# Other spacing and start addresses for the split-weight buffers in SBUF

## The diff under test

Three constants of the placement change, and `w_split` becomes a tensor with an axis for the buffer. The distance from one weight buffer to the next goes from 2080 to 2056 elements (8320 to 8224 bytes), the first buffer starts 8 elements (32 bytes) lower, and `hid_split` starts 48 elements (192 bytes) higher. `x_split` stays. The instructions, their order and their waits are the same.

```diff
 SPLIT = ("ffn0", "pw1", "pw2", "ffn1", "ffn2", "ffn3")
 HALF_BUFS = 4
-HALF_ROOM = SLOT + 32
+HALF_ROOM = SLOT + 8
...
         ROWS_AT = 15944
-        SPLIT_ROOM = (HALF_BUFS - 1) * HALF_ROOM + SLOT
-        LOW = ROWS_AT - HALF_BUFS * SLOT - 112
-        HID_AT = ROWS_AT + 2 * KD * T
+        LOW = ROWS_AT - HALF_BUFS * SLOT - 120
+        HID_AT = ROWS_AT + 2 * KD * T + 48
...
-        w_split = split_tensor("w_split", [P, SPLIT_ROOM], LOW)
+        w_split = split_tensor("w_split", [P, HALF_BUFS, HALF_ROOM], LOW)
         x_split = split_tensor("x_split", [P, 2, KD, T], ROWS_AT)
         hid_split = split_tensor("hid_split", [P, 2, 2, 2, T], HID_AT)
-        assert LOW + SPLIT_ROOM <= ROWS_AT and HID_AT + 8 * T <= ARENA
+        assert LOW + HALF_BUFS * HALF_ROOM <= ROWS_AT and HID_AT + 8 * T <= ARENA
...
         def half_part(n, o, part):
-            at = (HALF[n] + o) % HALF_BUFS * HALF_ROOM + part * D
-            return w_split[:, at:at + D].rearrange("p (k c) -> p k c", k=KD)
+            return w_split[:, (HALF[n] + o) % HALF_BUFS, part * D:part * D + D].rearrange("p (k c) -> p k c", k=KD)
```

## What the kernel has to compute

```python
def swiglu_ffn(h, w1, w3, w2):            # 1024 x 2816, 1024 x 2816, 2816 x 1024
    return (jax.nn.silu(h @ w1) * (h @ w3)) @ w2

def conv_module(h, w_pw1, w_dw, g_norm, w_pw2):
    u = h @ w_pw1
    ...
    return u @ w_pw2

for i in range(2):
    h = h + 0.5 * swiglu_ffn(rmsnorm(h, ffn_norm1[i]), ...)
    m = rmsnorm(h, mix_norm[i])
    h = h + (conv_module(m, ...) if i % 2 == 0 else mla(m, ...))
    h = h + 0.5 * swiglu_ffn(rmsnorm(h, ffn_norm2[i]), ...)
```

## Baseline

| what | value |
|---|---|
| time, median of 3 runs | 1743.0 us (1742.98 to 1744.41) |
| profiled execution | 1742.98 us, span 1741.2 us |
| PE busy | 1589.6 us (91%), 13,799 matmuls |
| DVE busy | 848.0 us (49%) |
| ACT busy | 678.3 us (39%) |
| DMA | 431.90 MB, 248 GB/s mean |
| matmuls on `w_split` | 6,912, from 12.3 to 988 us |

### Its profile

How to read it: one execution, slowest core, us unless ns; L and a number is a source line. 1 busy time by engine, 2 the same in 40 slices (tenths; PEclk the granted TensorE clock), 3 DMA queues, 4 the chain that set the end, 5 groups by cost and what they waited for, 6 DMA issues and landing times.

```text
span 1741.2 us, 31753 instructions
## 1 busy us (share of the span) xinstructions
PE 1589.6 (91%) x13799; PEld 1346.3 (77%) x13799; DVE 848.0 (49%) x1159; ACT 678.3 (39%) x904; POOL 0.2 (0%) x4
## 2 busy tenths in 40 slices
PE   8999999999999999999999999999998876766765
PEld 7999986999999999879999889897884422422422
DVE  6656695865676666766656567955220000000001
ACT  5444545644454445454444556667221100100101
POOL 0000000000000000000000000000000000000000
PEclk9999999999999999999999999999999978987988
DMA  9755479765546555535655433357759999999997
GB/s 293 255 193 193 145 208 305 236 197 191 197 146 217 193 193 167 202 122 175 212 193 169 145 97 121 99 165 275 269 212 408 426 427 427 425 429 426 426 426 319
DMA packets 193902, 431.90 MB, mean 248 GB/s; under 512 B 8387, under 2 KB 150901, under 8 KB 178708
## 3 DMA queue, kind: packets, MB, share of 16 engines
q1 hardware_dynamic: 193812, 430.58, 68.2%
HBM read 428.62 MB, written 1.93 MB: 247 GB/s over the span
## 4 chain that ended last, share of the span: by engine, by line
PE 56%; DMA 22%; DVE 6%; ACT 2%; issue 1%; another core or an unknown queue 0%; DVEq 0%; ACTq 0%
PE banks L809 10%; PE banks L811 10%; PE banks L810 10%; DMA arena<-in_w_exp_down 5%; DMA ring<-in_w_exp_gate 3%; DMA xn<-in_w_exp_up 3%; DMA h<-in_w_exp_down 3%; DMA squares<-in_w_exp_gate 3%; DMA arena<-in_w_exp_up 3%; DMA ring<-in_w_exp_up 2%; PE banks L1261 2%; PE banks L1263 2%; PE banks L1262 2%; PE banks L1406 2%; PE banks L1536 2%; PE banks L1440 2%
## 5 line engine op out<-in xcount | busy, mean ns | idle before, releaser
L809 PE MATMUL banks<-x_split,w_split 128*128 128x256 f32 x1600 | 447.0, 279 | 8.6 <-DVE w_split L2167 5.7
L2167 DVE TENSOR_TENSOR w_split<-ring,w_split 128x1024 fp32r<-128x1024 f32 x288 | 345.5, 1223 | 224.0 <-ACT w_split L1628 223.8
L810 PE MATMUL banks<-x_split,w_split 128*128 128x256 f32 x1600 | 442.8, 277 | 0.0
L811 PE MATMUL banks<-x_split,w_split 128*128 128x256 f32 x1600 | 442.8, 277 | 0.0
L1628 ACT ACTIVATE w_split<-ring 128x1024 fp32r<-128x1024 f32 x287 | 294.7, 1052 | 155.4 <-PE banks L811 149.3
L809 PEld LDWEIGHTS banks<-x_split,w_split 128*128 128x128 f32 x1600 | 301.2, 188 | 12.0 <-issue 6.3
L810 PEld LDWEIGHTS banks<-x_split,w_split 128*128 128x128 f32 x1600 | 301.2, 188 | 0.3
L811 PEld LDWEIGHTS banks<-x_split,w_split 128*128 128x128 f32 x1600 | 301.1, 188 | 0.0
L809 PE MATMUL banks<-hid_split,w_split 128*128 128x256 f32 x704 | 194.8, 277 | 1.8 <-DVE hid_split L2244 1.8
L811 PE MATMUL banks<-hid_split,w_split 128*128 128x256 f32 x704 | 194.4, 276 | 0.0
L810 PE MATMUL banks<-hid_split,w_split 128*128 128x256 f32 x704 | 194.4, 276 | 0.0
(11 more groups left out here) (484 smaller groups left out, 2295.6 us busy)
## 6 DMA issues: line engine op xcount, KB each, us to landing
ring<-in_ffn_w SPq DMA_DIRECT2D x131, 1024.0 KB, 5.3
arena<-in_w_exp_gate SPq DMA_DIRECT2D x13, 2048.0 KB, 45.3
ring<-in_w_mod SPq DMA_DIRECT2D x24, 1024.0 KB, 5.8
arena<-in_w_exp_down SPq DMA_DIRECT2D x12, 2048.0 KB, 45.0
arena<-in_w_exp_up SPq DMA_DIRECT2D x11, 2048.0 KB, 45.7
ring<-in_w_in SPq DMA_DIRECT2D x21, 1024.0 KB, 5.4
ring<-in_w_exp_down SPq DMA_DIRECT2D x9, 2048.0 KB, 44.2
ring<-in_w_exp_gate SPq DMA_DIRECT2D x7, 2048.0 KB, 46.0
```

What stands on the lines that cost most here:

```text
L809: mm(out_, hi, moving(0), start=start, stop=False, **kw)
L810: mm(out_, hi, moving(1), start=False, stop=False, **kw)
L811: return mm(out_, lo, moving(0), start=False, stop=stop, **kw)
L2167: ins = dve.tensor_tensor(half_part(n, o, 1), half_slot(n, o, columns), half_part(n, o, 0).bitcast(F32), ALU.subtract)
```

## Forecast, written ahead of the run

TensorE was taken to bound the stages changed: 0.75 of 6,912 matmuls slowing by 4.2 ns adds 21.8 us (29 us if all slow), all reaching the end. Expected 1762 us, range 1728 to 1773; chance of slower 0.55.

## Measured

Slower: a run takes 1.6% more time than it did.

The changed kernel takes 1769.6 us (median of 4 runs, 1767.81 to 1773.76) against 1743.0 us before: ratio 1.0156, 95% interval 1.0145 to 1.0169, so 26.6 us more. The profiled execution spans 1769.5 us, 28.3 us more.

A forecast was written before the change was run, and what follows sets the result against it.

The forecast's parts named there:

- its rule: Three-product matmuls on `w_split`: operand distance modulo 128 bytes sets spacing; only a distance of 64 keeps it fast.
- the stage is bound by TensorE: Stages with the 6,912 `w_split` matmuls: they start back to back, so all added time is on TensorE's path.
- the distance between the operands modulo 128 bytes matters: `w_split` matmuls: 113.3 ns at a distance of 64, 117.5 ns in another stage with both operands at 0.
- two placements: `w_split` at 0 with moving operands at 64, 113.3 ns; a stage with other buffers, both at 0, 117.5 ns.
- one weight buffer in four keeps the fast spacing with each moving operand: `w_split` matmuls: for each moving operand one buffer stays at 64; the three others may slow, 21.8 us.
- The size of the slow spacing: `w_split` matmuls: 4.2 ns more each on 0.75 of 6,912, 21.8 us; 29 us if all slow.
- a stage with other buffers: Same matmul form elsewhere: 20 steps from 1099.82 to 1102.17 us, 117.5 ns each, both operands supposedly at 0.
- the 29 us: Loss if all 6,912 `w_split` matmuls fall to the slower spacing.
- The rivals: Staggered phases avoiding more collisions, 1728.5 us (faster: 0.32); the address playing no part, no change (same: 0.13).
- staggered buffers collided less than equal ones: `w_split` matmuls: spacing falls 4.2 ns on about half, 14.5 us, so 1728.5 us; chance of faster 0.32.
- the address played no part: `w_split` matmuls: operand placement does not affect spacing, so nothing changes; chance of the same time 0.13.

## Looking back

### Why the prediction was right in its direction and mechanism, and where its rule was too simple

**The main cause.** The change executes the same instructions and slows TensorE itself. The spacing, which is the time from one matmul's start to the next, went on the split weights from 113.3 ns to between 117 and 120 ns on nine tenths of the halves (a half is the 24 matmuls on one weight buffer), because the weight buffers no longer lie where they did relative to the moving operands (`x_split`, and `hid_split` for the hidden activations). Distances are in bytes modulo 128, from the weights up to the moving operand. Three runs show it. With the four weight buffers moved as in the change (starts at 96, 0, 32 and 64 modulo 128 bytes) and the hidden activations left where they were, the kernel took 1770.2 us, the whole loss. With weights and both moving operands shifted together by 64 bytes it took 1743.7 us against 1743.1 us, no loss. With the changed kernel's code, buffer axis included, but a buffer distance and starts that bring back the old distances modulo 128 bytes and leave the hidden activations in place, it took 1745.5 us against 1743.3 us (ratio 1.0009, interval 0.9999 to 1.0019).

**That the stage is bound by TensorE, so every ns per matmul reaches the end: right.** In 100 us of a feed-forward TensorE was busy throughout in both kernels, with 885 matmuls before and 849 after, at the full granted clock. The stretch from the first to the last of the 6,912 matmuls grew by 27.3 us, and the kernel by 26.6 us.

**That the distance between the operands modulo 128 bytes matters: right, within one kernel.** With only the weights moved, the buffer at a distance of 64 took 113.8 ns, those at 96, 32 and 0 took 118.8, 120.0 and 118.3 ns, whichever moving operand was used. The prediction read this off two placements and gave a slower kernel a chance of only 0.55.

**That one weight buffer in four keeps the fast spacing with each moving operand: this step failed for the hidden activations.** In the changed kernel the buffer at a distance of 64 from the hidden activations took 117.9 ns. With the other activations, the buffer at 64 took 113.3 to 114.4 ns in 25 of its unbroken halves (no step of 140 ns or more) and 117.9 ns in 18. Of the four distances tried, 0, 32, 64 and 96, only 64 allowed the fast spacing, as no unbroken half at another came below 117 ns. But it does not suffice: with the hidden activations alone moved by 128 bytes, which keeps their distance at 64, the matmuls on them took 117.9 ns and the kernel 1752.4 us. The same pair, weights at 64 and hidden activations at 0, took 113.3 ns when it followed other fast pairs and 117.9 ns in the changed kernel, where it followed a slow one.

**The slow spacing is in the kernel before too.** There every distance is 64, yet a half that follows an interruption can run slowly. Three rows of TensorE's timeline in the kernel before, each the start of a half:

```profile
213.12 0.28 PE L809 MATMUL banks<-x_split,w_split 128*128 128x256 f32 x1
...
215.95 0.28 PE L809 MATMUL banks<-x_split,w_split 128*128 128x256 f32 x1
...
218.67 0.28 PE L809 MATMUL banks<-x_split,w_split 128*128 128x256 f32 x1
```

The first half took 117.9 ns per matmul and the second 113.3, with nothing longer than 140 ns between any two starts and the granted clock at 1.00. The half ahead of them, slow as well, had opened with a step of 307 ns behind matmuls on other operands. So the placement decides what TensorE keeps up in a steady stretch, and is not all that sets the spacing. The prediction had no such term.

**The size of the slow spacing: too small.** The prediction took 4.2 ns, read from a stage with other buffers, and 75% of the matmuls, 21.8 us. Measured were 4.0 to 6.9 ns, on nine tenths of the unbroken halves (224 of 249). The steps on `x_split` cost 18.7 us more and those on `hid_split` 11.2 us, together more than the 29 us that the prediction gave for all matmuls at the slower spacing. Longer steps gave back 2.6 us, and only by this luck did the time stay under that bound. The stage that gave the 4.2 ns was also misread: the prediction put both its operands at 0, but in two of every three matmuls there the weights start at 32 modulo 128 (`w_gates`, at byte 195,744 of each partition). The distances there are thus 96 and 0; neither is 64, so the inference held.

**The rivals: both fell.** If staggered buffers collided less than equal ones, some spacing would have dropped; no unbroken half in any run was below the 113.3 ns of the kernel before. If the address played no part, nothing would have changed; the ratio of 1.0156 (1.0145 to 1.0169) is clear of 1.

**What stays open.** The profile shows when matmuls start, not why. Why a distance of 64 bytes modulo 128 between weights and moving operand permits the fast spacing, why moving the hidden activations by 128 bytes upsets it (by their place against the other activations, or by their own address), and why the slow spacing can last for three halves after the operand that brought it, was not settled. Nor was what an interruption does to start it. Nothing here separates the reading of weights from that of the moving operand, as each of these matmuls has its own weight load.

### What to carry to other kernels

When a stage is bound by back-to-back matmuls, divide a stretch of the timeline by the number of starts and compare stages: 113.3 ns in one and 117.5 ns in another, with one shape, type and clock, can mean that the placement of operands costs time, though a stretch right after an interruption can be slow at a good placement too. The place to look is the distance between weights and moving operand, so when a buffer is re-spaced, keep the start of every copy, and of every operand that takes its place in the stream, in the same relation; here weight buffers 32 bytes apart modulo 128, in place of 0, cost 1.6%. Test a placement by timing the whole stream, since one pair's spacing depends on the pair that ran before it.

### What the runs showed of the hardware

- TensorE's spacing for fp32r matmuls of 128x128 by 256 columns with the granted clock at 1.00 was 113.3 to 114.4 ns or 117.3 to 120.2 ns in every unbroken half. Of the distances 0, 32, 64 and 96 bytes modulo 128 between the two operands, only 64 gave the fast values.
- The spacing depends on history: with weights and `x_split` at the same bytes in two runs, halves on `x_split` took 113.3 ns in the steady part of a feed-forward in one, and 117.5 to 117.9 ns in the other for three halves after slow ones on `hid_split`, which lay 128 bytes higher there (1745.5 against 1764.6 us). In the kernel before, a half at a distance of 64 took 117.9 ns soon after an interruption, and the next 113.3 ns.
- Writes by other engines had no visible part: 119.8 ns with VectorE and ScalarE idle, 120.0 ns with VectorE at work, on the same buffer. The Trainium skill (SBUF — State Buffer, "SBUF: two separate sides") says that the ports of TensorE, ScalarE and VectorE's own pair never wait on anyone; for the writes of ScalarE and VectorE into the buffers this trace agrees, by those two numbers.
- The Trainium skill (SBUF — State Buffer, "A bandwidth-pool intuition that's wrong (but worth ruling out)") gives TensorE a second, independent read port for weight loads. Here the spacing rose from 113.3 to 120.2 ns on one of the buffers when only the places of the weights were changed, so a port of its own does not make the time free of where the operands lie; no run here shows whether a port is what costs it.
